# Attention normalisation behind both heads of a pair, and three-pass order in the units that follow their tiles, in a two-layer hybrid decoder trunk

### Which function is being tuned?

```python
for l in range(DEPTH):                       # DEPTH = 2, SEQ = 512, D_MODEL = 1024, float32
    h = rms_norm(x, mix_norm_g[l])
    p_gdn, p_mla, p_rwkv, p_dsa, p_gate = _split(h @ w_in[l], SLAB_SPLITS)
    y_a, y_b, y_c, y_d = gdn(...), mla(...), rwkv7(...), dsa(...)   # each then @ w_out_*
    g_a, g_b, g_c, g_d = _split(sigmoid(p_gate), GATE_SPLITS)
    merged = g_a * y_a + g_b * y_b + g_c * y_c + g_d * y_d
    x = x + merged @ w_o[l]
    hm = rms_norm(x, mlp_norm_g[l])
    x = x + square(relu(hm @ w_up[l])) @ w_down[l]
...
# mla and dsa, for each block of 128 queries and each of 4 heads:
sc = where(allowed, q @ k.T * scale, NEG_INF)    # dsa: allowed = the top 128 keys of an indexer
pr = softmax(sc)
o  = pr @ v
```

### Which lines change?

There are three edits. In `split_product`, a unit that waits for its tiles one by one now waits for its low weight part first, and then takes all three passes of a tile together instead of the lo·hi pass of all tiles at the end. In VectorE's attention, the divisions of steps i-1 and i are both done in the odd step i, behind both heads' scores, instead of step i-1's division in every step i. At the end of the second attention the low parts of the merged tiles come ahead of the next merge instead of behind it.

```diff
             def split_product(g, b, hi, lo, sem_name=None, k0=0, between=None):
 
                 s = g % SPLIT
+                if sem_name:
+                    pe.wait_ge(S["split_lo"], g + 1)
+                    for k in range(KT):
+                        pe.wait_ge(S[sem_name], k0 + k + 1)
+                        mm(b[:], w_hi[:, s, k, :], hi[:, k, :], start=k == 0, stop=False)
+                        mm(b[:], w_hi[:, s, k, :], lo[:, k, :], start=False, stop=False)
+                        ins = mm(b[:], w_lo[:, s, k, :], hi[:, k, :], start=False, stop=k == KT - 1)
+                    return ins
                 for k in range(KT):
-                    if sem_name:
-                        pe.wait_ge(S[sem_name], k0 + k + 1)
                     mm(b[:], w_hi[:, s, k, :], hi[:, k, :], start=k == 0, stop=False)
                     mm(b[:], w_hi[:, s, k, :], lo[:, k, :], start=False, stop=False)
...
                         v.tensor_tensor_reduce(V["ss"][:, i % 4, 0:n], b[:, 0:n], bias(qt), -scale, 3e38, ADD, ALU.min,
                                                att[:, 0, i % 4:i % 4 + 1]).then_inc(S[x + "_ss"], 1)
                         reached(x + "_ss")
-                    if i >= 1:
-                        j = i - 1
+                    for j in (i - 1, i) if i % 2 else ():
                         n = (steps[j][0] + 1) * P
                         e_ = V["ss"][:, j % 4, 0:n]
                         dve.wait_ge(S[x + "_p"], at(l, x + "_p", j + 1))
...
                 for i in range(5):
-                    if i < 4:
-                        merge(l)
                     if i >= 1:
                         for m in range(2 * i - 2, 2 * i):
                             dve.wait_ge(S["mg_hi"], at(l, "mg_hi", m + 1))
                             v.tensor_tensor(mg_lo[:, m, :], mg[:, m, :], mg_hi[:, m, :].bitcast(F32), SUB).then_inc(S["mg_lo"], 1)
+                    if i < 4:
+                        merge(l)
```

### What does the profiler show before the change?

One profiled execution on the slowest core, in us unless ns is written; L12 is line 12 of the kernel. 1 busy time (PEld: TensorE's weight loads), 2 busy tenths in 40 slices (PEclk: granted clock), 3 DMA queues, 4 the chain that ended last, 5 costly groups with the idle time before them and its releaser, 6 DMA issues.

```text
span 2008.4 us, 32189 instructions
## 1 busy us (share of the span) xinstructions
PE 1957.3 (97%) x13220; PEld 1550.1 (77%) x13220; DVE 1100.3 (55%) x1827; ACT 794.9 (40%) x1304; POOL 794.7 (40%) x617
## 2 busy tenths in 40 slices
PE   7999999999999999999999999999999999999997
PEld 6788887766677888888877878777676788888886
DVE  8786756888743322222487666389886342222223
ACT  6443613345353432332354354234545444332323
POOL 3432513433334444444444133244332444444442
PEclk9999999999999999999999999999999999999999
DMA  6220212321322333233332111123122233323322
GB/s 236 84 70 29 64 44 63 97 61 43 126 74 78 119 96 95 95 100 99 95 126 84 40 41 61 54 75 94 53 86 82 74 94 95 95 95 96 104 95 74
DMA packets 52066, 170.05 MB, mean 85 GB/s; under 512 B 5824, under 2 KB 14144, under 8 KB 51280
## 3 DMA queue, kind: packets, MB, share of 16 engines
q1 hardware_dynamic: 50928, 163.97, 25.5%
q0 software_dynamic: 992, 4.02, 0.6%
HBM read 160.88 MB, written 7.08 MB: 84 GB/s over the span
## 4 chain that ended last, share of the span: by engine, by line
PE 84%; DVE 11%; ACT 2%; issue 1%; DMA 0%; POOL 0%; ACTq 0%; SPq 0%; DVEq 0%
PE bank_a L513 12%; PE bank_a L514 12%; PE bank_a L519 12%; PE bank_v L519 7%; PE bank_v L513 7%; PE bank_v L514 7%; PE bank_v L671 3%; DVE arena L2061 1%; DVE arena L1576 1%; DVE m L2059 1%; PE bank_a L821 1%; PE bank_f L604 1%; DVE mg L1582 1%; PE bank_v L590 1%; DVE mg L1751 1%
## 5 line engine op out<-in xcount | busy, mean ns | idle before, releaser
L478 POOL TENSOR_TENSOR w_lo<-ring,w_hi 128x512 fp32r<-128x512 f32 x536 | 733.2, 1389 | 879.2 <-ACT w_hi L1225 870.3
L513 PE MATMUL bank_a<-h_hi,w_hi 128*128 128x512 f32 x1296 | 518.0, 400 | 0.0
L514 PE MATMUL bank_a<-h_lo,w_hi 128*128 128x512 f32 x1296 | 505.2, 390 | 0.0
L1225 ACT ACTIVATE w_hi<-ring 128x1024 fp32r<-128x1024 f32 x268 | 281.6, 1051 | 222.9 <-DVE arena L2194 212.4
L519 PE MATMUL bank_a<-h_hi,w_lo 128*128 128x512 f32 x1296 | 320.4, 389 | 0.0
L513 PEld LDWEIGHTS bank_a<-h_hi,w_hi 128*128 128x128 f32 x1296 | 243.2, 188 | 67.6 <-issue 16.7
L514 PEld LDWEIGHTS bank_a<-h_lo,w_hi 128*128 128x128 f32 x1296 | 243.4, 188 | 54.6 <-issue 5.3
L519 PEld LDWEIGHTS bank_a<-h_hi,w_lo 128*128 128x128 f32 x1296 | 243.1, 188 | 50.5
L513 PE MATMUL bank_v<-parts,w_hi 128*128 128x512 f32 x640 | 250.5, 391 | 2.7 <-DVE parts L2163 2.7
L514 PE MATMUL bank_v<-parts,w_hi 128*128 128x512 f32 x640 | 249.1, 389 | 0.0
L1576 DVE TENSOR_TENSOR sg<-bank_v,sg 128x512 f32<-128x512 f32 x112 | 77.4, 691 | 295.9 <-PE bank_v L519 239.4
(11 more groups left out here) (305 smaller groups left out, 2710.8 us busy)
## 6 DMA issues: line engine op xcount, KB each, us to landing
ring<-in_w SPq DMA_DIRECT2D x268, 512.0 KB, 3.5
out_ring<-in_w SPq DMA_DIRECT2D x64, 128.0 KB, 3.5
x_dram<-arena SPq DMA_DIRECT2D x2, 2048.0 KB, 9.0
arena<-x_dram SPq DMA_DIRECT2D x2, 2048.0 KB, 9.2
arena<-in_x SPq DMA_DIRECT2D x2, 1024.0 KB, 9.0
out_x<-arena SPq DMA_DIRECT2D x4, 512.0 KB, 4.0
consts<-in_const SPq DMA_DIRECT2D x1, 1253.0 KB, 13.3
arena<-tabs POOLq DMA_DIRECT2D x2, 512.0 KB, 3.9
```

Of the source, the lines that this page charges most:

```text
L478: ins = nc.gpsimd.tensor_tensor(w_lo[:, g % SPLIT, ks, :], raw, w_hi[:, g % SPLIT, ks, :].bitcast(F32), ALU.subtract)
L513: mm(b[:], w_hi[:, s, k, :], hi[:, k, :], start=k == 0, stop=False)
L514: mm(b[:], w_hi[:, s, k, :], lo[:, k, :], start=False, stop=False)
L1225: act_fn(w_hi[:, g % SPLIT, :, :], ring[:, g % RING, :, :], ACT.Copy).then_inc(S["split_hi"], 1)
```

### How fast was the old version?

| | |
|---|---|
| time, median of 3 | 2008.43 us (2008.21 to 2009.43) |
| profiled execution, time | 2010.22 us |
| profiled execution, span | 2008.4 us |
| mean granted TensorE clock | 0.993 of full speed |
| TensorE (PE) busy | 1957.3 us, 97% of the span |
| VectorE (DVE) busy | 1100.3 us, 55% |
| ScalarE (ACT) busy | 794.9 us, 40% |
| GpSimd (POOL) busy | 794.7 us, 40% |
| chain that ended last | PE 84%, DVE 11%, ACT 2%, issue 1% |

### What was predicted before the run?

The prediction took TensorE, busy 97% of the span, as the bound, with only its stalls able to change. It summed 7 (attentions) + 3.8 (wo units) - 0.8 (low weights) = 10 us, giving 1998.4 us, range 1993 to 2005.5 us.

### What happened to the run time?

The kernel needs nearly the same time, 0.42% more.

The changed kernel takes 2017.77 us (median of 5, 2014.65 to 2020.26) against 2008.43 us (median of 5, 2007.52 to 2010.0) before: 1.0042 times as long, 95% interval 1.0028 to 1.0057. The forecast was 1998.4 us and faster. The profiled execution has a span of 2016.0 us, 7.6 us more than before.

What follows compares the result with a forecast made beforehand.

Steps and rivals of the forecast that it cites:

- hides partly behind the even head's division: Both attentions, odd steps: VectorE waits for the exponential it has just fed, partly hidden; no size given in the sum.
- an earlier TensorE would bring VectorE forward: First attention (m): VectorE's last low part follows TensorE, so an earlier TensorE moves it forward too; no separate size.
- waits behind selection work there would go: First attention (m): the transposes' waits for divisions behind selection work go, within the 7 us counted as gained.
- Half of the 3.0 us wait would come back: Second attention (d): division moves ahead of two merges, but half the 3.0 us wait returns at step 2.
- Seven of 11.3 us gained in the attentions: Attention transposes: of 11.3 us in eight waits for VectorE's division, 7 us counted as gained.
- The first wo unit, 3.8 us in two layers: First wo unit: waits for merged tiles' low parts and late tiles vanish, about 1.9 us a layer, 3.8 in all.
- The slip of 0.8 us for low weights wanted early: Tile-following units: low weights wanted at the start may be late by tenths, minus 0.8 us; wo's are in time.
- the fourteen units at half a microsecond: Part of the slower case: fourteen units with low weights late by half a microsecond, 7 us.
- the way to the other side: Whole kernel: late low weights and exponential waits outweigh the gain, about 2013 us; chance of slower 0.05.
- exponentials that delay the selection: Part of the slower case: VectorE's waits for exponentials delay selection and so the d attention by 4 us a layer.

### Why was the prediction wrong?

- **What bounds the kernel.** The prediction said that TensorE bounds it and that only its stalls can change. That held: the busy time of TensorE is 1957.3 us before and 1957.5 us after, and what was lost (9.3 us between the medians, 7.6 us between the profiled executions) stands in stalls, with a stretch of slow clock behind one of them.
- **The main cause: the divisions paired in the odd step.** With this edit alone the kernel took 2020.69 us against 2009.2 us. VectorE takes its instructions in the order of the program. In each odd step it now asks for the exponential of the scores that it has just finished, and stands still until ScalarE has made it: 9.4 us in the first attention of layer 0, where it had been 0.9 us. The top-k selection and the next pair's scores queue behind that wait. From its first transpose to its last products that attention took 43.77 us instead of 36.46 us, and 43.68 instead of 36.55 us in layer 1: 14.4 us lost in all. With the selection and merges moved between the two divisions, so that VectorE works while ScalarE makes the exponential, the kernel took 2010.29 us.
- **The step that failed.** The prediction named this wait, said that it hides partly behind the even head's division, and gave it no term in the sum. Put at nothing, it cost the first attentions of the two layers 14.4 us net. Two things were missed. The even head's division and reciprocal take 0.4 to 0.7 us, but the odd head's exponential stands in ScalarE's queue behind a sigmoid and a weight unit of 1.07 us, once behind an output weight too, and single waits were 2.58 and 2.16 us. And VectorE had no slack in that attention: before the change it waited 0.9 us for scores there. The slack of a stage decides, not the wait: with the pairing in the second attention alone, VectorE waited 9.2 us for exponentials and the kernel took 2007.44 us (0.9984 to 1.0003 of before), as before the change it had waited 13.0 us for TensorE's scores there.
- **That an earlier TensorE would bring VectorE forward** in the first attention, and that the waits behind selection work there would go, came out the other way round. VectorE's last low part in it came at 499.65 us instead of 491.99 us in layer 0. TensorE waited for VectorE's divisions 1.11 and 2.64 us and for a sigmoid's bank 2.08 us, since ScalarE, too, goes in the order of the program and had stood 2.74 us waiting for late scores. The Trainium skill ("Perfetto Trace Analysis", Optimizing Scalar/DVE Operations) has a sentence on this: "If Scalar/Vector aren't saturated, but are causing bubbles on other engines, breaking up instructions may allow work to be completed sooner." The trace agrees with its first half, VectorE being busy 55% of the span and yet the cause of the stalls. Its remedy, smaller instructions, was tried in no run here. What was tried is another order of the same instructions, the selection and merges between the two divisions.
- **Half of the 3.0 us wait would come back** at the next pair, said the prediction. Nearly all did: with the pairing in the second attention alone, 2.13 us at the next scores and 0.68 us at the next transposes. The scores wait for a bank that VectorE empties only after both merges. Behind that place this kernel was 3.0 us further ahead of the one before in layer 0, and 0.2 us less far ahead in layer 1. Most of those 3.0 us are of the clock, as told in the last section.
- **Seven of 11.3 us gained in the attentions** was therefore wrong in sign: the first attentions lost 14.4 us and the second gained 2.7 us, so 11.7 us were lost. The transposes' waits are 10.1 us after, and 5.6 us for a sigmoid's bank and 5.2 us for scores behind merges are new.
- **The first wo unit, 3.8 us in two layers.** Right, and a little more: with the pairing taken out, the kernel took 2004.71 us against 2009.2 us, 0.9979 (0.997 to 0.9989). The time from the unit's first matmul to the reading of its bank fell from 7.81 to 5.73 us in layer 0 and from 7.83 to 5.72 us in layer 1, 4.2 us in all. Three-pass order and the earlier low parts were not run apart, so their shares stay open.
- **The slip of 0.8 us for low weights wanted early, and the fourteen units at half a microsecond** of the way to the other side, did not show. TensorE's waits for a low weight are one of 1.2 us before and one of 1.2 us after. The other half of that sentence, exponentials that delay the selection, is what happened, at 7.3 us in layer 0 and 7.1 us in layer 1 instead of the 4 us a layer named there.

### What carries over to other kernels?

An engine that takes its instructions in order should have other work between feeding another engine and asking for the result. Before putting a consumer right behind its producer, look in the waits of that stage for slack that could take the round trip, here 13.0 us in one attention and under a microsecond of waits for scores in the other. Take the other engine's latency from what stands in its queue (up to 2.6 us here), not from the 0.5 us of its instruction. Where an edit has parts, run them apart: here two of the three edits together gained 0.2% and the third lost 0.6%.

### What did the runs show of the hardware?

A stall of TensorE can cost more than its own length. In the kernel before, a transpose of the second attention waited 2.97 us until 536.99 us, and the 6.7 us behind it ran at a granted clock of 0.52, an estimated 3.2 us of full speed lost. With the pairing in the second attention alone, the stalls there were 2.13 and 0.68 us with matmuls between. In layer 0 the clock stayed at 1.00, and in layer 1 it fell to 0.50 behind stalls of the same length. Without the divisions paired anywhere, but with the two other edits, a stall of 2.98 us at the same place was followed by a clock of 0.74 over 6.6 us. Stretches, first of the kernel before, then of the kernel with the pairing in the second attention alone, in layer 0 and in layer 1:

```profile
536.90:543.60 6.70, 6.61 (x21) 3.93 (x22) 2.09 (x12) 1.95 (x9) 0.00 (x0) 0.52 0.36 117
```

```profile
540.00:543.00 3.00, 3.00 (x19) 1.88 (x15) 1.74 (x8) 1.72 (x9) 0.00 (x0) 1.00 0.03 10
...
1524.00:1528.00 4.00, 4.00 (x14) 2.08 (x13) 1.19 (x6) 1.71 (x8) 0.00 (x0) 0.50 0.18 59
```

A granted clock of 0.50 is the lower of the two levels, 1.2 GHz of 2.4. At it, matmuls of 512 columns start 0.43 us apart (1524.17 and 1524.60 us in layer 1 of that kernel) where they start 0.23 us apart at 1.00 (534.15 and 534.38 us). The Trainium skill ("TensorE: Matmul & The Clock Gate", What's actually happening) describes these two levels and says that recent activity chooses between them. The traces agree as far as they go: the falls shown here stand behind stalls. Stalls of the same length brought a fall in one layer and not in the other, so a few microseconds of such a gain are uncertain from layer to layer and from execution to execution.
